# Gate scans, convolutions and Silu of an mLSTM branch packed into earlier steps of a windowed attention

## The diff under test

The gate scan of a whole direction runs in each of steps 0 and 1, and one whole convolution (five taps) in each of steps 2 to 9. ScalarE applies Silu to two blocks in each of steps 10 to 13, instead of four in each of steps 18 and 27. The operations and their results are the same.

```diff
@@ ScalarE, loop over k @@
-                if k in (18, 27):
-                    for n in range(MH) if k == 18 else range(MH, 2 * MH):
+                if 10 <= k < 14:
+                    for n in range(2 * (k - 10), 2 * (k - 10) + 2):
                         act.wait_ge(conv_done, n + 1)
                         act.activation(qkm[:, n, :], qkm[:, n, :], ACT.Silu, bias=vecs[:, V_CONVB + n:V_CONVB + n + 1]).then_inc(conv_silu, 1)
@@ VectorE @@
-            def gate_scan(d, third):
+            def gate_scan(d):
                 f, i = slice(64 * d + 32, 64 * d + 36), slice(64 * d, 64 * d + 4)
                 rev = (lambda a: a) if d == 0 else (lambda a: a[:, ::-1])
-                if third == 0:
-                    ... (two operations; two more each for third == 1 and third == 2)
+                dve.wait_ge(gate_ln, d + 1)
+                run(dve.scalar_tensor_tensor(R_(3, i), R_(0, f), 0.0, R_(2, f), ALU.min, ALU.subtract))
+
+                run(dve.tensor_tensor_scan(rev(R_(4, i)), rev(R_(3, i)), rev(R_(5, i)), 0.0, ALU.add, ALU.add))
+
+                run(dve.tensor_tensor(arow[i, :], R_(0, i), R_(4, i), ALU.subtract))
+                run(dve.tensor_tensor_scan(rev(R_(3, i)), rev(arow[i, :]), rev(arow[i, :]), 0.0, ALU.max, ALU.max))
+                run(dve.tensor_scalar(negM[i, :], R_(3, i), -1.0, None, ALU.mult))
+                run(dve.tensor_tensor(nmrow[i, :], negM[i, :], R_(4, i), ALU.subtract), gr)
...
-            def conv(n, k):
+            def conv(n):
                 m, c = divmod(n, MH)
                 y = qkm[:, n, :]
-                tap = vecs[:, V_CONV + n * TAPS + k:V_CONV + n * TAPS + k + 1]
-                if k == 0:
-                    run(dve.tensor_scalar(y, cpad[m][:, c, 0:SEQ], tap, None, ALU.mult))
-                else:
-                    run(dve.scalar_tensor_tensor(y, cpad[m][:, c, k:k + SEQ], tap, y, ALU.mult, ALU.add), cv if k == TAPS - 1 else step)
+                tap = lambda k: vecs[:, V_CONV + n * TAPS + k:V_CONV + n * TAPS + k + 1]
+                run(dve.tensor_scalar(y, cpad[m][:, c, 0:SEQ], tap(0), None, ALU.mult))
+                for k in range(1, TAPS):
+                    run(dve.scalar_tensor_tensor(y, cpad[m][:, c, k:k + SEQ], tap(k), y, ALU.mult, ALU.add), cv if k == TAPS - 1 else step)
@@ VectorE, loop over k @@
-                if k < 6:
-                    gate_scan(k // 3, k % 3)
-                elif k < 6 + MH * TAPS:
-                    for n in range(2 * (k - 6), 2 * (k - 6) + 2):
-                        conv(n // TAPS, n % TAPS)
+                if k < 2:
+                    gate_scan(k)
+                elif k < 10:
+                    conv(k - 2)
                 dve.wait_ge(c2_exp, 2 * k + 2)
```

More of the change, by code:

```diff
@@ L1383, in _ @@
             run(dve.memset(vm[:, :, P:P + 1], 1.0))
-            def gate_scan(d, third):
+            def gate_scan(d):
                 f, i = slice(64 * d + 32, 64 * d + 36), slice(64 * d, 64 * d + 4)
                 rev = (lambda a: a) if d == 0 else (lambda a: a[:, ::-1])
-                if third == 0:
[L1389 to L1394, removed]
-                else:
-                    run(dve.tensor_scalar(negM[i, :], R_(3, i), -1.0, None, ALU.mult))
-                    run(dve.tensor_tensor(nmrow[i, :], negM[i, :], R_(4, i), ALU.subtract), gr)
+                dve.wait_ge(gate_ln, d + 1)
[5 more added lines that the diff above has]
+                run(dve.tensor_tensor(nmrow[i, :], negM[i, :], R_(4, i), ALU.subtract), gr)
```

## What the kernel has to compute

```python
proj = h @ w_in[l]
qa, ka, va, qm, km, vm, om, gm, mg = split_cols(proj, IN_SPLITS)
ya = windowed_gqa(qa, ka, va, ...)            # 4 query blocks x 8 heads, window 128
ym = mlstm_branch(qm, km, vm, om, gm, ...)

# in mlstm_branch
qk = jnp.concatenate([qm, km], axis=-1)       # 8 blocks of 128 channels
qk = depthwise_conv(qk, conv_w, width=5) + conv_b
qk = jax.nn.silu(qk)
# gates: log_sigmoid, then a cumulative sum and a running maximum along the tokens,
# once forwards and once backwards
```

## Baseline

| | |
|---|---|
| time, median of 3 (lowest to highest) | 2296.09 us (2295.74 to 2297.64) |
| profiled execution, time / span | 2296.09 / 2294.2 us |
| TensorE busy, whole span | 2032.1 us (89%) |
| VectorE, ScalarE, GpSimd busy | 680.6, 586.4, 675.6 us |
| chain that ended last | PE 69%, DMA 17%, DVE 10% |
| the loop of 32 steps | about 1337 to 1562 us of the span |
| gate scan of one direction, six operations' means added | 5.06 us |
| granted TensorE clock, 1350 to 1360 / 1360 to 1370 / 1370 to 1380 / 1380 to 1390 us | 1.00 / 0.96 / 0.87 / 1.00 |
| table load of ScalarE | 1.283 us |

### Its profile

How to read it: one execution, slowest core, us unless ns; L and a number is a source line. 1 busy time by engine, 2 the same in 40 slices (tenths; PEclk the granted TensorE clock), 3 DMA queues, 4 the chain that set the end, 5 groups by cost and what they waited for, 6 DMA issues and landing times.

```text
span 2294.2 us, 29116 instructions
## 1 busy us (share of the span) xinstructions
PE 2032.1 (89%) x10614; PEld 1437.0 (63%) x10615; DVE 680.6 (30%) x1145; ACT 586.4 (26%) x984; POOL 675.6 (29%) x383
## 2 busy tenths in 40 slices
PE   8987889999989998999998899997894887777774
PEld 7864668888878876888887777774782322222221
DVE  2448631101052233110106465543546000000002
ACT  2136323332212222333221133554320000000000
POOL 4421134444623433444462422222230000000000
PEclk9998999999999999999999999999896999999997
DMA  7311023333313333333330412210116899999996
GB/s 206 109 59 40 19 87 97 96 96 100 118 48 97 97 100 96 97 97 95 100 121 27 142 56 65 74 56 10 55 62 247 328 426 427 427 426 426 426 421 241
DMA packets 155402, 362.38 MB, mean 158 GB/s; under 512 B 16671, under 2 KB 88991, under 8 KB 130752
## 3 DMA queue, kind: packets, MB, share of 16 engines
q1 hardware_dynamic: 142880, 341.35, 40.5%
q10 hardware_dynamic: 7664, 11.64, 1.9%
q0 software_dynamic: 4784, 8.40, 1.0%
HBM read 355.58 MB, written 14.68 MB: 161 GB/s over the span
## 4 chain that ended last, share of the span: by engine, by line
PE 69%; DMA 17%; DVE 10%; issue 2%; ACT 1%; SPq 0%; POOL 0%; DVEq 0%; POOLq 0%; ACTq 0%
PE ps L1758 20%; PE ps L1760 19%; PE ps L1759 19%; DMA wpair<-l_expert 16%; PE ps L2189 5%; PE ps L2120 1%; DVE hres L1131 1%; PE ps L2055 1%; PE ps L2077 1%; DVE nmax L1209 1%; PE ps L2101 1%; DVE attn L1219 1%; DVE ratio L1216 1%; DVE hres L1126 1%; PE ps L1775 1%
## 5 line engine op out<-in xcount | busy, mean ns | idle before, releaser
L981 POOL TENSOR_TENSOR wlo<-wraw,whi 128x1024 fp32r<-128x1024 f32 (+2 forms) x244 | 571.2, 2345 | 972.7 <-ACT whi L615 972.2
L1758 PE MATMUL ps<-xhi,whi 128*128 128x512 f32 x1152 | 454.1, 394 | 4.0 <-DVE xlo L1110 2.7
L1760 PE MATMUL ps<-xhi,wlo 128*128 128x512 f32 x1152 | 450.0, 391 | 0.0
L1759 PE MATMUL ps<-xlo,whi 128*128 128x512 f32 x1152 | 450.0, 391 | 0.0
L615 ACT CAST whi<-wraw 128x1024 fp32r<-128x1024 f32 (+2 forms) x244 | 245.8, 1014 | 632.5 <-PE ps L1760 593.4
L2189 PE MATMUL ps<-wpair,mx 128*32 128x512 f32 (+1 forms) x2048 | 245.3, 625 | 83.1 <-DMA wpair<-l_expert 81.8
L1758 PEld LDWEIGHTS ps<-xhi,whi 128*128 128x128 f32 x1152 | 217.4, 189 | 53.7 <-issue 9.2
L1760 PEld LDWEIGHTS ps<-xhi,wlo 128*128 128x128 f32 x1152 | 217.2, 189 | 46.0
L1759 PEld LDWEIGHTS ps<-xlo,whi 128*128 128x128 f32 x1152 | 217.6, 189 | 44.3
L2189 PEld LDWEIGHTS ps<-wpair,mx 128*32 128x32 f32 x2048 | 73.0, 114 | 254.4 <-issue 254.3
L1283 DVE TENSOR_TENSOR scr<-scr,ps 128x1024 f32<-128x1024 f32 x22 | 26.9, 1222 | 408.1 <-ACT scr L767 408.1
(11 more groups left out here) (403 smaller groups left out, 2389.5 us busy)
## 6 DMA issues: line engine op xcount, KB each, us to landing
wpair<-l_expert SPq DMA_DIRECT2D x192, 1024.0 KB, 25.4
wraw<-ffn_w_gate SPq DMA_DIRECT2D x88, 256.0 KB, 2.8
wraw<-ffn_w_up SPq DMA_DIRECT2D x88, 256.0 KB, 3.0
wraw<-ffn_w_down SPq DMA_DIRECT2D x44, 512.0 KB, 3.5
wraw<-w_in SPq DMA_DIRECT2D x36, 512.0 KB, 3.6
wraw<-attn_w_qkv SPq DMA_DIRECT2D x24, 512.0 KB, 8.7
wraw<-conv_w_in SPq DMA_DIRECT2D x96, 128.0 KB, 2.2
wraw<-attn_w_o SPq DMA_DIRECT2D x8, 512.0 KB, 3.5
```

What stands on the lines that cost most here:

```text
L981: pool.tensor_tensor(l, wraw[:, s, :, 0:cols], h.bitcast(F32), ALU.subtract).then_inc(w_lo, 1)
L1758: pe.matmul(dst, ahi, bhi, start=start, stop=False)
L1759: pe.matmul(dst, ahi, blo, start=False, stop=False)
L1760: return pe.matmul(dst, alo, bhi, start=False, stop=stop)
```

## A guess before measuring

TensorE was taken as the bound. Terms 1.7 + 0.5 + 1.2 + 1.3 + 2.5 - 2.1 gave +5.1 us, plus 1.4 us for the clock: predicted 2302.5 us, range 2298 to 2307.

## Timing with the edit

Run time went up by 0.67%.

| | before | after |
|---|---|---|
| time, median of 5 (lowest to highest) | 2296.09 us (2295.21 to 2297.64) | 2314.73 us (2307.92 to 2315.38) |
| ratio, 95% interval | | 1.0067 (1.0051 to 1.0084) |
| profiled execution, time / span | 2296.09 / 2294.2 us | 2321.09 / 2319.3 us |
| from step 0's to step 31's first matmul | 218.25 us | 238.00 us |

The kernel became slower by 18.6 us. The profiled execution of the changed kernel is 6 us above its median. Beside the profiled execution before, its span is 25.1 us longer: 19.75 us lie in the loop, 4.6 us ahead of it and 0.7 us behind it. The code outside the loop is not changed (only seven of GpSimd's subtractions ahead of it are smaller in three of the experiments), and it took between 2068.7 and 2081.3 us in the profiled executions of the eight kernels of this document.

The account below looks back on a forecast made before the run.

Parts of the forecast that it names:

- new waits for VectorE: Steps 0 to 9: softmax later than TensorE's next transposes, terms 1.7 + 0.5 + 1.2 + 1.3 us.
- clock: TensorE's granted clock: longer new waits likely bring one more fall like the earlier one (estimated 1.7 us); 1.4 us added.
- ScalarE's wait: Step 14: two Silu and a table load in step 13 delay the Sigmoid that frees the banks, +2.5 us.
- old waits: TensorE's earlier waits for the probabilities, 2.1 us in the whole stretch, go away.
- step 0's scans: Step 0: one direction's 5.1 us gate scan brings the probabilities near 1345.7, wanted at 1343.95, +1.7 us.
- the convolutions of steps 2 and 4: Short steps 2 and 4: a whole 3.5 us convolution instead of two taps costs about 0.6 us each.
- step 5: Step 5: a whole convolution, and four banks also copied out of PSUM, costs 0.8 us.
- steps 1 and 9: Step 1, nearly balanced, +0.5 us; step 9, with a convolution and four bank copies, 0.5 us.

## Afterwards

### Why the prediction was wrong

The prediction said 2302.5 us, 6.4 more than before, with a range to 2307; the kernel took 2314.73 us, 18.6 more. (Its terms, 5.1 and 1.4 us, add up to 6.5.) The direction was right, and the size was off by a factor of three. The main cause of the measured loss is that the packed side work makes VectorE late for TensorE, which waited for it in steps 1, 3, 5, 6 and 9: VectorE was busy 77.4 of the 87.0 us of steps 0 to 9, and nine of its operations there were held up by about 2 us each by the subtractions with which GpSimd makes the low halves of the weights. Cutting these subtractions to 4 columns took 12.0 us off the changed kernel's loop and 3.9 us off the old one's.

In the prediction's own terms, for the 19.75 us that the loop lost: new waits for VectorE 9.9 us (3.68, 2.74, 2.78, 0.23, and 0.5 more in step 9), where it had 4.7; clock 9.4 us net, where it had 1.4; ScalarE's wait 2.5 us, as predicted; old waits gone 2.1 us, as predicted.

*The waits from the length of the side work itself: near, but for two terms.* The prediction put 1.7 us on step 0's scans, 0.6 us each on the convolutions of steps 2 and 4, and 0.8 us on step 5, each of which TensorE meets one step later. With GpSimd's subtractions cut to 4 columns, TensorE waited 1.71, 0.80, 0.81 and 0.73 us in steps 1, 3, 5 and 6. The 0.5 us for each of steps 1 and 9 did not appear there, and the sum of these terms, 4.7 us, stood against 4.05 us measured. In the changed kernel itself the wait in step 9 for VectorE's copies did grow by 0.5 us, from 1.05 to 1.55, but it was 1.05 us again with the subtractions cut, so that half microsecond was GpSimd's and its agreement with the prediction luck. The sum of 4.7 us leaves GpSimd out.

*The step that failed first: what a VectorE operation costs.* The prediction took 0.75 us for a tap and 1.21 us for a scan from means of the kernel before, where the side work of a step mostly ended before GpSimd started, and it had no term for GpSimd. ScalarE splits a weight behind each exponential, and GpSimd starts when that is done: in step 2 at 1363.59 us, 1.81 us after VectorE began its side work at 1361.78. One third of a gate scan or two taps (1.1 to 2.3 us in the profile before) mostly ended by then. A whole convolution of 3.6 us or a whole gate scan of 5 us was still running in every step in which GpSimd split a weight, and the operation that VectorE started next did not finish until GpSimd was done. In the side work of steps 0, 1, 2 and 4 to 9 one operation was longer by 1.96 to 2.08 us; step 3, in which GpSimd split nothing, had none. The waits in front of the transposes thus became 3.68, 2.74 and 2.78 us instead of 1.71, 0.80 and 0.81: 2.0 us more in each, which is one hold-up.

The profile before had a sign of this. Its groups by line, over the loop, give VectorE's final scaling 978 ns in the mean, and those of the profile after 387 ns:

```profile
L1449 DVE TENSOR_SCALAR scr<-scr,rsum 128x256 f32<-128x256 f32 (+1 forms) x32 | 31.3, 978 | 1.1
```

```profile
L1446 DVE TENSOR_SCALAR scr<-scr,rsum 128x256 f32<-128x256 f32 (+1 forms) x32 | 12.4, 387 | 1.1
```

So GpSimd had held up the scaling before as well, nine times (31.3 less 12.4 us is 18.9, at some 2.1 us each), mostly in steps with room to spare: of these nine, only those in steps 20 and 22 were followed by a wait of TensorE, 0.46 us each. Two additions of one column, in steps 1 and 4, were held up too, by 2.0 and 2.1 us, which makes eleven operations against nine after. The change did not make VectorE meet GpSimd more often; it moved the meetings into steps that had no room. The Trainium skill, in "SBUF — State Buffer", section "SBUF: two separate sides", says that VectorE and GpSimd share a port pair under an exclusive lock, which a VectorE operation with two SBUF inputs also meets while GpSimd reads SBUF: whoever starts first holds it for the whole instruction. The taps, which read `cpad` and `qkm`, agree with it: 2.75 us beside the 2.48 us subtraction, and 752 ns in the mean with the subtraction cut.

*The step that failed next, the clock: the term was too small, and its nature was misread.* The prediction allowed 1.4 us for it. TensorE's matmuls went to 0.43 us apart, the level of 1.2 GHz, behind five waits (3.68, 2.74, 2.78, 1.55 and 2.48 us) and came back to 0.22 to 0.23 us, the level of 2.4 GHz, 3.0 to 4.4 us later. The mean granted clock was 1.00 from 1345 to 1350 us and 0.51 from 1350 to 1357 us, so the first fall began while TensorE still waited, until 1352.22 us. Steps 1, 3, 5, 9 and 14 lost 2.2, 2.7, 2.6, 1.9 and 1.6 us to it over their waits, 11.1 us before rounding, against 1.7 us in the kernel before. Yet in the first steps most of that was no separate loss. With TensorE kept busy by idle matmuls in steps 1, 3 and 5, these steps lost 7.2 us of their length, and the loop only 0.85 us: steps 2 and 6 grew by 2.3 and 4.2 us, since TensorE met VectorE's lateness there instead, in waits of 2.28 and 2.83 us, and the second was followed by a fall of the clock of its own. With the subtractions cut, where VectorE was less late, eight idle matmuls in step 1 won 1.5 us there, and steps 2 and 3 did not grow, in a single execution. By these two runs the fall of the clock is a price of its own only where nothing else is about to hold TensorE up.

*ScalarE's wait: right.* The prediction had the Sigmoid of step 14 late by 2.5 us, behind two Silu operations and a table load of 1.28 us. The wait was 2.48 us. With Silu alone put back to steps 18 and 27, step 14 took 7.80 us in place of 11.92. The 1.6 us over the wait are clock, which the prediction had not placed there.

*The old waits: right, and small.* The prediction subtracted 2.1 us for them. The two of 0.46 us in steps 21 and 23 went, and steps 21 and 23 gained 1.07 us with them. The one of 1.16 us in step 5 gave way to one of 2.78 us.

The accounts of the 19.75 us: without GpSimd's hold-ups 11.65 us (steps 1 to 6 5.95 us, of them 4.05 us waits; step 9 1.6 us of clock, which the same kernel with eight idle matmuls in step 1 did not lose behind the same wait; step 14 4.1 us), and 8.1 us that only GpSimd's subtractions bring, net of the 3.9 us that they cost the old order. The gate scans alone, packed into steps 0 and 1, added 3.1 us to the old loop with GpSimd at work, and moving Silu back took 4.25 us off the new one; the remainder, 12.4 us, goes with the packed convolutions; this part is by subtraction, as no run packed the convolutions alone. What ends the slow clock, and why the clock fell behind some waits and not behind others (not behind one of 2.28 us, but behind one of 1.16 us), these runs do not show.

### What to carry to other kernels

Side work that VectorE does "in the shadow" of another engine should be sized to the shortest step and to the moment at which GpSimd starts, not to the mean step: here two taps mostly fitted and five did not. Before adding to VectorE, look for operations of one shape whose mean time is far above their fastest. Here the difference was a neighbour holding them up, and it followed the work to where that was moved. And when a clock loss is to be won back, ask first which engine would be waited for next.

### What the runs showed of the hardware that was not expected

- A GpSimd subtraction of 128x1024 float32 (2.4 to 2.9 us) held up the VectorE operation that began next until it ended, even a scan over 4 partitions (3.29 us in place of 1.22), a multiplication by a constant over 4 partitions (2.38 us in place of 0.42) or a subtraction over 4 partitions (2.82 us in place of 0.68, in the kernel with idle matmuls in steps 1, 3 and 5). The tap already running when it began was not stretched (0.76 us in step 2).
- Waits of TensorE of 0.73, 0.80 and 0.81 us had no slow clock behind them: the steps with 0.80 and 0.81 took 8.10 and 8.14 us, which is 7.25 and the wait to within 0.1 us. Longer waits mostly had one, but not always: the wait of 2.28 us in step 2 of the kernel with idle matmuls in steps 1, 3 and 5 had none (6.84 us is 4.52 and the wait to within 0.05 us), while one of 1.16 us in the kernel before had. The wait of 1.05 us in step 9 had one in the changed kernel with GpSimd's subtractions cut, and none in four others.
- With GpSimd's subtractions cut, eight idle matmuls in step 1 replaced a wait of 1.71 us and 1.67 us of slow clock by a step that was 1.9 us longer than undisturbed, in one execution. So idle work on TensorE can pay where TensorE isn't made to wait again soon.
